# A chunked recurrence on 64x64 blocks instead of masked 128x128 blocks, and half of the output product moved ahead of the group norm

**Profile.** One profiled execution on the slowest core, in us unless ns is written; L12 is line 12 of the kernel. 1 busy time (PEld: TensorE's weight loads), 2 busy tenths in 40 slices (PEclk: granted clock), 3 DMA queues, 4 the chain that ended last, 5 costly groups with the idle time before them and its releaser, 6 DMA issues.

```text
span 1978.7 us, 25415 instructions
## 1 busy us (share of the span) xinstructions
PE 1870.6 (95%) x9406; PEld 1580.4 (80%) x9406; DVE 1549.6 (78%) x1458; ACT 1152.2 (58%) x1099; POOL 59.4 (3%) x84
## 2 busy tenths in 40 slices
PE   7989779999997899999999999999999998988998
PEld 7989767887876788888888888888888887777777
DVE  6875566888675779889798897888978886675685
ACT  5632144334464667767677676776767765564554
POOL 2000000110110000000000000000000000000000
PEclk9989599999998799999999999999999999988999
DMA  6301338997421699998999989999999993522421
GB/s 226 128 1 20 78 89 297 319 331 259 156 90 65 255 373 346 361 380 330 375 345 361 376 334 370 349 360 373 338 370 348 362 371 125 159 83 77 155 94 56
DMA packets 162265, 489.01 MB, mean 247 GB/s; under 512 B 8506, under 2 KB 13755, under 8 KB 162064
## 3 DMA queue, kind: packets, MB, share of 16 engines
q1 hardware_dynamic: 153536, 458.21, 63.7%
q0 software_dynamic: 8656, 29.82, 4.7%
HBM read 485.36 MB, written 2.62 MB: 247 GB/s over the span
## 4 chain that ended last, share of the span: by engine, by line
PE 56%; issue 9%; DVE 3%; ACT 1%; DMA 0%; POOLq 0%; POOL 0%; DVEq 0%; ACTq 0%
PE bank L1143 17%; PE bank L1145 17%; PE bank L1144 17%; PE bank L1623 2%; PE bank L1688 1%; DVE weights_at L1893 1%; PE bank L1763 0%; PE bank L1633 0%; PE bank L1634 0%; PE bank L1788 0%; DMA BIG<-in_w_in 0%; DVE x_low L1920 0%; DVE SM L2718 0%; PE bank L1138 0%; ACT weights_at L2829 0%
## 5 line engine op out<-in xcount | busy, mean ns | idle before, releaser
L2475 DVE TENSOR_TENSOR expert_weights_low<-BIG,expert_weights_high 128x2048 fp32r<-128x2048 f32 x336 | 750.6, 2288 | 57.3 <-ACT expert_weights_high L3110 57.0
L3110 ACT ACTIVATE expert_weights_high<-BIG 128x2048 fp32r<-128x2048 f32 x336 | 625.2, 1922 | 65.9 <-DMA BIG<-in_o_moe_up 40.9
L1143 PE MATMUL bank<-expert_weights_high,expert_x_high 128*128 128x512 f32 x896 | 352.1, 393 | 2.4 <-DVE expert_x_low L2540 2.3
L1145 PE MATMUL bank<-expert_weights_low,expert_x_high 128*128 128x512 f32 x896 | 349.6, 390 | 0.0
L1144 PE MATMUL bank<-expert_weights_high,expert_x_low 128*128 128x512 f32 x896 | 349.5, 390 | 0.0
L1893 DVE TENSOR_TENSOR weights_at<-BIG,weights_at 128x2048 fp32r<-128x2048 f32 (+2 forms) x100 | 219.1, 2191 | 84.9 <-ACT weights_at L2829 82.8
L2829 ACT ACTIVATE weights_at<-BIG 128x2048 fp32r<-128x2048 f32 (+2 forms) x100 | 183.6, 1836 | 174.9 <-DMA BIG<-in_e_ffn_down 39.5
L1143 PE MATMUL bank<-weights_at,x_high 128*128 128x512 f32 (+2 forms) x608 | 241.9, 398 | 19.9 <-DVE x_low L1920 7.7
L1145 PE MATMUL bank<-weights_at,x_high 128*128 128x512 f32 (+2 forms) x608 | 237.8, 391 | 0.0
L1144 PE MATMUL bank<-weights_at,x_low 128*128 128x512 f32 (+2 forms) x608 | 237.3, 390 | 0.0
L1143 PEld LDWEIGHTS bank<-expert_weights_high,expert_x_high 128*128 128x128 f32 x896 | 168.7, 188 | 37.0 <-DVE expert_x_low L2540 2.4
(11 more groups left out here) (405 smaller groups left out, 2296.8 us busy)
## 6 DMA issues: line engine op xcount, KB each, us to landing
BIG<-in_o_moe_gate SPq DMA_DIRECT2D x112, 1024.0 KB, 5.1
BIG<-in_o_moe_up SPq DMA_DIRECT2D x112, 1024.0 KB, 5.3
BIG<-in_o_moe_down SPq DMA_DIRECT2D x112, 1024.0 KB, 5.2
BIG<-in_w_ada POOLq DMA_DIRECT2D x48, 512.0 KB, 4.9
BIG<-in_w_in SPq DMA_DIRECT2D x20, 1024.0 KB, 5.0
BIG<-in_o_w_qkv SPq DMA_DIRECT2D x12, 1024.0 KB, 5.1
BIG<-in_e_w_in SPq DMA_DIRECT2D x10, 1024.0 KB, 5.1
BIG<-in_e_ffn_gate SPq DMA_DIRECT2D x10, 1024.0 KB, 5.6
```

What stands on the lines that cost most here:

```text
L1143: mm(b, high_l, high_r, start=start, stop=False, skip_group_check=not check)
L1145: last = mm(b, high_l, low_r, start=False, stop=stop, skip_group_check=not check)
L2475: tt_(E_WL[q % E_SLOTS], half(q % E_SLOTS), E_WH[q % E_SLOTS].bitcast(F32), SUB).then_inc(w_low, 1)
L3110: f(E_WH[q % E_SLOTS], half(q % E_SLOTS), ACT.Copy).then_inc(w_high, 1)
```

**Starting point.**

| | us |
|---|---|
| time, median of 3 runs (1972.89 to 1981.99) | 1977.06 |
| the profiled execution | 1980.46 |
| its span | 1978.7 |
| TensorE (PE) busy | 1870.6 (95%) |
| VectorE (DVE) busy | 1549.6 (78%) |
| ScalarE (ACT) busy | 1152.2 (58%) |

**Task.**

```python
def even_mixer(xn, ...):
    proj = xn @ w_in
    lru_x, lru_g, rw = jnp.split(proj, [LRU_WIDTH, 2 * LRU_WIDTH], axis=-1)   # LRU_WIDTH = 512
    h = rg_lru(causal_dwconv(lru_x, conv_w, conv_b), ...)
    y_lru = jax.nn.gelu(lru_g) * h
    y_rwkv = rwkv7_mixer(rw, ...)       # 8 heads of 64; ends with a group norm per head
    y = jnp.concatenate([y_lru, y_rwkv.astype(y_lru.dtype)], axis=-1)
    return y @ w_out                    # 1024 x 1024
```

**Modification.** The two chunks of a pair are no longer two corners of a masked 128x128 block. Each is a 64x64 block of its own: tokens of the pair stay in the 128 partitions, the columns are 64, and every matmul is done once for partitions 0 to 63 and once for 64 to 127. Masks and work tiles are half as wide, VectorE masks whole groups of eight blocks at once, and the state tiles hold 64 columns a head pair, so that their mask goes. The scores and the read-outs of even and odd heads go to separate banks (q = 0, 1). O takes its part from the state right after Z is issued, and is finished after dS. The output product's weight tiles come in the order of the input halves; the LRU halves of both column groups are multiplied before the wait for the group norm, the RWKV halves after the transposes, and VectorE's and ScalarE's work for them is moved to match. Elsewhere one pair of semaphore increments becomes one increment by two.

```diff
+    def in_chunk(a):
+        return np.concatenate([a[0:HALF, 0:HALF], a[HALF:, HALF:]], 0)
...
-    for c in range(2):
-        halves.over_k(("w_out", c), I["e_w_out"][0], c * BANK, BANK, ("w_out", c, TT - 1))
+    for j in range(2):
+        for c in range(2):
+            src = I["e_w_out"][0][j * W:(j + 1) * W, c * BANK:(c + 1) * BANK].rearrange("(k p) n -> p k n", p=P)
+            halves.add(("w_out", c, j), [KD // 2, BANK], src, ("w_out", c, TT - 1) if j else None)
...
-        AL = v3(R(18944, 2048), 16)
-        YI = v3(R(20992, 2048), 16)
+        AL = v3(R(18944, 1024), 16)
+        YI = v3(R(20992, 1024), 16)
...
-            for u in range(8):
-                tt, h = u // 4, u // 2 % 2
-                r = slice(64 * h, 64 * h + 64)
-                for name, src in (("AB", KB), ("CB", KT)):
-                    b = fill(pe, (name, u))
-                    for j in range(2):
-                        c = 2 * (u % 2) + j
-                        last = mm(b[:, j * T:(j + 1) * T], src[r, c, tt * P:(tt + 1) * P],
-                                  QR[r, c, :, tt * P:(tt + 1) * P], start=True, stop=True)
...
+            def head_blocks(name, tt, lhs, rhs, n):
+
+                b = [fill(pe, (name, tt, q)) for q in range(2)]
+                for c in range(4):
+                    for q in range(2):
+                        for k in range(2):
+                            r, t = slice(HALF * q, HALF * q + HALF), slice(tt * P + HALF * k, tt * P + HALF * k + HALF)
+                            last = mm(b[q][HALF * k:HALF * k + HALF, c * n:(c + 1) * n], lhs(r, c, t), rhs(r, c, t),
+                                      start=True, stop=True)
+                        if c == 3:
+                            last.then_inc(filled, 1)
...
+            chunks = [slice(0, HALF), slice(HALF, P)]
             for n, s in enumerate(LEVELS):
                 for gr in range(4):
                     pe.wait_ge(inverse_in, 4 * n + gr + 1)
                     b = fill(pe, ("U", s, gr))
                     for i in range(4):
-                        last = mm(b[:, i * P:(i + 1) * P], AM[:, 4 * gr + i, :], YI[:, 4 * gr + i, :],
-                                  start=True, stop=True)
+                        for r in chunks:
+                            last = mm(b[r, i * HALF:(i + 1) * HALF], AM[r, 4 * gr + i, :], YI[r, 4 * gr + i, :],
+                                      start=True, stop=True)
...
-                            last = mm(b[:, i * P:(i + 1) * P], lhs[:, k, :], rhs[:, k, :],
-                                      start=True, stop=True)
+                            for r in chunks:
+                                last = mm(b[r, i * HALF:(i + 1) * HALF], lhs[r, k, :], rhs[r, k, :],
+                                          start=True, stop=True)
...
+                out = [fill(pe, ("O", c, q)) for q in range(2)]
                 if c:
                     pe.wait_ge(state_ready, c)
-                    group(("Z", c), state(0))
-                    wait_taken(pe, ("Z", c))
+                    from_state([fill(pe, ("Z", c, q)) for q in range(2)], 0, True, True)
+                    from_state(out, 1, True, False)
+                    wait_taken(pe, ("Z", c, 1))
...
+            pe.wait_ge(y_low, 1)
+            w_out_half(0, 0)
+            w_out_half(1, 0)
             pe.wait_ge(gn_ready, 1)
             to_channels(("OT",), 2, ...)
-            by_token(("w_out", 0), ("w_out", 0), BANK, lambda j: pe.wait_ge(y_low, j + 1))
-            by_token(("w_out", 1), ("w_out", 1), BANK, lambda j: columns_after(j, "ffn", ("w_out", 0, 1)))
+            pe.wait_ge(y_low, 2)
+            w_out_half(0, 1)
+            w_out_half(1, 1, first_columns_after_w_out)
...
-            for u in range(4):
-                q = slice(4 * u, 4 * u + 4)
-                b = take(v, ("A", u)).rearrange("p (h t) -> p h t", h=4)
-                V(tt_(AL[:, q, :], b, bc(cst("after_same"), 1, [P, 4, P]), MUL), ev)
+            for tt in range(TT):
+                q = blocks_of(tt)
+                take(v, ("A", tt, 1))
+                x = bank[:, 2 * tt * BANK:(2 * tt + 2) * BANK].rearrange("p (q x) -> p q x", q=2)[:, :, 0:4 * HALF]
+                V.twice(tt_(AL[:, q, :].rearrange("p (q c) t -> p q c t", q=2),
+                            x.rearrange("p q (c t) -> p q c t", c=4), after, MUL), ev)
...
-                    b = take(v, ("dS", c)).rearrange("p (h t) -> p h t", h=4)
-                    V(tt_(DS, b, bc(cst("same_head"), 1, [P, 4, P]), MUL), ev)
+                    b = v3(take(v, ("dS", c))[:, 0:4 * HALF], 4)
                     if c:
-                        V(tt_(DS, DS, ST[c % 2], ADD))
+                        V(tt_(DS, b, ST[c % 2], ADD), ev)
...
                 elif c == 3:
                     lambda_difference()
+                    y_lows(0)
                     low(2)
...
-            y_lows(0)
             v.wait_ge(gn_root, 1)
             V(d.reciprocal(s_var, s_var))
             V(tt_(heads, heads, bc(s_var, 2, [P, 16, 64]), MUL), gn_ready)
+            low()
```

More of the change, by code:

```diff
@@ L74, in const_tables @@
         "same_head": same,
-        "before_same": same & (j < t),
-        "until_same": same & (j <= t),
-        "after_same": same & (j > t),
+        "before_chunk": in_chunk(j < t),
+        "until_chunk": in_chunk(j <= t),
+        "after_chunk": in_chunk(j > t),
+        "ident_chunk": in_chunk(j == t),
         "before": (j < t),
@@ L81, in const_tables @@
     for s in (1, 2, 4, 8, 16, 32):
-        parts[f"join{s}"] = (j // (2 * s) == t // (2 * s)) & (j % (2 * s) >= s) & (t % (2 * s) < s)
-    parts["join1_up"] = parts["join1"].T
+        join = (j // (2 * s) == t // (2 * s)) & (j % (2 * s) >= s) & (t % (2 * s) < s)
+        parts[f"join{s}"] = in_chunk(join)
+        if s == 1:
+            parts["join1_up"] = in_chunk(join.T)
     parts["future"] = np.concatenate([np.zeros((P, P)), np.where(t > j, MASKED, 0.0)], 1)
@@ L190, in make_plan @@
                 add(("bonus", u), "v")
-    for u in range(8):
-        add(("AB", u), "v")
-        add(("CB", u), "v")
-    for u in range(4):
-        add(("A", u), "v")
+    for tt in range(TT):
+        for at, name in enumerate(("AB", "CB")):
+            for q in range(2):
+                add((name, tt, q), "v", 4 * tt + 2 * at + q)
+    for tt in range(TT):
+        for q in range(2):
+            add(("A", tt, q), "v", 2 * tt + q)
     for u in range(4):
@@ L211, in make_plan @@
     for c in range(4):
-        if c:
-            add(("Z", c), "v")
-        add(("SA", c), "v")
+        for q in range(2 if c else 0):
+            add(("Z", c, q), "v", q)
+        add(("SA", c), "v", 2)
         if c < 3:
-            add(("dS", c), "v")
-        add(("O", c), "a")
+            add(("dS", c), "v", 3)
+        for q in range(2):
+            add(("O", c, q), "a", 4 + 2 * (c % 2) + q)
     for u in range(2):
@@ L220, in make_plan @@
     row("w_out", 0)
+    add(("w_out", 1, 0), "v")
     norm("ffn", 0)
-    row("w_out", 1)
+    add(("w_out", 1, 1), "v")
     norm("ffn", 1)
@@ L495, in __call__, with twice @@
         instruction.then_inc(sem, 1)
+        self.eng.wait_ge(sem, self.made[sem.num])
+    def twice(self, instruction, sem):
+        self.made[sem.num] = self.made.get(sem.num, 0) + 2
+        instruction.then_inc(sem, 2)
         self.eng.wait_ge(sem, self.made[sem.num])
@@ L742, in build @@
         T1, T2 = (v3(XN[:, i, :], 4) for i in range(2))
-        B1T = v3(R(12800, 2048), 16)
-        CB2 = v3(R(14848, 4096), 16)
-        AL = v3(R(18944, 2048), 16)
-        YI = v3(R(20992, 2048), 16)
[L747 to L750, removed]
+        B1T = v3(R(12800, 1024), 16)
+        CB2 = v3(R(14848, 2048), 16)
+        AL = v3(R(18944, 1024), 16)
+        YI = v3(R(20992, 1024), 16)
+        XI = v3(YT[:, 0:4, :].rearrange("p a b -> p (a b)"), 16)
+        AM = v3(R(0, 1024), 16)
+        UU = v3(XN[:, 0, :], 16)
+        ST = [v3(R(2048, 256), 4), v3(R(5632, 256), 4)]
         ZS = R(2560, 512)
@@ L755, in build @@
         GSQ = v3(R(9728, 1024), TT)
-        DS = v3(R(6144, 512), 4)
+        DS = v3(R(6144, 256), 4)
         ROWB = R(23040, BIAS_ROW)
@@ L1312, in _ @@
             pe.wait_ge(chunk_ops, 1)
-            for u in range(8):
-                tt, h = u // 4, u // 2 % 2
-                r = slice(64 * h, 64 * h + 64)
-                for name, src in (("AB", KB), ("CB", KT)):
-                    b = fill(pe, (name, u))
-                    for j in range(2):
-                        c = 2 * (u % 2) + j
-                        last = mm(b[:, j * T:(j + 1) * T], src[r, c, tt * P:(tt + 1) * P],
-                                  QR[r, c, :, tt * P:(tt + 1) * P], start=True, stop=True)
[L1323 to L1330, removed]
+            def head_blocks(name, tt, lhs, rhs, n):
+                b = [fill(pe, (name, tt, q)) for q in range(2)]
+                for c in range(4):
+                    for q in range(2):
```

(151 more changed lines are left out.)

**After the run.** The kernel now needs 2.4% less time.

The time fell from 1977.17 to 1929.19 us (medians of four runs each; 1924.2 to 1934.07 after). The ratio is 0.9757, with a 95% interval of 0.9723 to 0.9790: about 48 us, against 26 us forecast. The profiled execution after took 1928.52 us, its span 1926.7 us; the span before was 1978.7 us.

The account below looks back on a forecast made before the run. The prediction took one chain of TensorE and VectorE, with nothing overlapping, to bound the first 270 us. Inverse 2, masks 6, chunks 11 and output product 7 sum to 26 us: 1977 becomes 1951 us, between 1925 and 1980.

Parts of the forecast that it names:

- The failed step: Inverse: double the passes on 64-column blocks, each taking half, keep a level near 11 us; 2 us saved over the stage.
- side branch: Inverse: blocks in opposite corners of the array work at the same time, giving 15 us more and 1936 us in all.
- the output product's 7 us: Output product: half, 48 matmuls, moves into TensorE's 10.33 us group-norm wait; a new wait appears behind; net 7 us.
- the other terms: Terms besides the output product: inverse 2 us, the masks before it 6 us, chunks 11 us.
- The masks: Before the inverse: masks shrink and about nine 0.69 us operations go, saving 6 us.
- The chunks: Chunks at half clock: 64 passes become 96 at about half each, 15.2 to 11.4 us a chunk; 11 us counted.
- The way to the other side: Inverse: 64-column passes cost nearly as much, or the clock falls to half; 10 us more per level, about 2000 us.

**Why the prediction was right in direction and too small.**

**The main cause.** The change made the kernel 48 us faster mainly because TensorE's passes (two make one float32 matmul) on 64x64 blocks cost a quarter of what they cost on 128x128 blocks, and not half. The three stages in which such passes do TensorE's work, the inverse, the value products and the chunks, became 42 us shorter; the stage of the scores and masks gave another 13 us. Before, a float32 pass took 0.112 us; after, it takes 0.030 us where blocks in opposite corners of the array come by turns, and 0.059 us where all blocks lie in one corner. In the triangular inverse, twice as many passes therefore keep TensorE busy for about half the time (29.0 us instead of 53.4), and the stage went from 53.6 to 32.7 us. With every matmul of the inverse issued twice and nothing else changed, the stage took 54.0 us and the kernel 1945.42 us, so the gain of the inverse is shown to hang on the pass price. For the chunks the same cause is read from the traces and was tested only in part.

**The failed step** is the sentence that passes on 64-column blocks take half, so that a level of the inverse (one of its five doubling steps) stays near 11 us and the inverse gives 2 us. Half is right for one corner of the array, the 64 rows and 64 columns that one block takes up. By turns the corners work at the same time, which halves it again: a level took 6.77 us. The prediction named this as a side branch worth 15 us in the inverse and 1936 us in all; the inverse gave 21 us, about 1 us of it because its first 4 us no longer ran at a clock of 0.62. The measured 1929.19 us lies near the low end of its range of 1925 to 1980 us, below even that branch. That the sum of 26 us was no further off is in part luck: the output product's 7 us did not come, while the other terms, put at 19 us, gave 53 us, and the value products, which had no term, 2.4 us more. That the corners overlap is shown by their order: with all stages run one corner after the other, blocks and masks unchanged, the 192 score passes took 10.58 instead of 4.91 us and the kernel 1940.5 us. Grouping the inverse alone made its stage 2.5 us longer and left the whole time at 1930.63 us, within the spread of the change, because the engine still overlaps the seam of two runs; how much of the gain would be left with no overlap at all was not measured. As an estimate from the one-corner price of 0.059 us, a level's 192 passes would need 11.3 us, so the inverse would have gained about nothing, as forecast. The Trainium skill's "TensorEngine Tiling (Array Packing)", section Key Properties, says that different tiles can run weight loads and matmuls in parallel; the traces agree (0.030 against 0.059 us).

**The masks** were put at 6 us and gave 13.2, from first score to first U. The prediction counted only the operations behind the A blocks (about 14.5 to 7.7 us of VectorE) and left out the masks of the score blocks, which went from 24 operations in 13.2 us to 6 in 5.7 us. That the narrower masks made most of this gain, and not the cheaper score passes, is read from the traces and not shown by a run of its own; with the corners one after the other the score passes took 5.7 us more and the stage only 2.9 us more.

**The chunks** were put at 11 us and gave 18.8. The forecast of half clock was right (0.53 before, 0.56 after), and so was the forecast that VectorE's work between the chunks would keep some of the gain back (it is now busy for 24.31 us, TensorE for 23.44); the pass was mis-sized again. At half clock 32 passes by turns take 1.97 us, 0.054 each once the last one's length (0.31) is taken off, where the prediction's sum had 0.12. No run takes the 18.8 us apart: with the chunks' passes run one corner after the other the stage still took only 43.2 us, and how much the cheaper passes, the narrower vector operations and the earlier start of O's state part each gave stays open.

**The value products** were not in the sum: 64 passes in 7.4 us became 128 in 3.9, a gain of 2.4 us in the stage from the same cause.

**The output product** was put at 7 us, for moving half of it into the wait for the group norm, and gave about nothing: 1.0 to 1.5 us in the traces, none in the time. Putting its old order back left the time at 1929.9 us; moving it alone, without the blocks, left the kernel at 1977.93 us against 1976.34. The moved half takes 13.3 us at a clock of 0.78, ends 2.5 us after the group norm's result, and then TensorE waits 7.01 us for the transposed half and starts it at the half clock. The old order had worked on the first half of the sum exactly in that wait. The prediction saw the new wait but not that it nearly cancels the old one. The stretch from the end of the recurrence to the SwiGLU product as a whole became 1.4 us longer, since the blocks bring the recurrence's end forward while VectorE's two weight splits (4.62 us) still stand ahead of the group norm: the group norm began 3.7 us after the last O was copied out, where before it began at once.

**The way to the other side**, in which thinner work lets the clock fall to half in the inverse, did not come: the clock there stayed at 1.00. But it is near. With VectorE's and ScalarE's work in the inverse lengthened to what it was before, and the cheap matmuls kept, TensorE idled 1.52 us before some groups, the granted clock fell (0.71 and 0.61 in two windows of 5 us) in the middle of every second level, and the stage took 47.9 us. So the inverse's gain needed both halves of the change: cheap passes, shown by doubling them, and narrow vector work, which alone bought nothing.

**What to carry to other kernels.**

When a masked block wastes most of its area, price the smaller block by two factors, its column count and whether neighbouring instructions land in different corners of the array, and order the loop so that they do. When one engine's share of a tight ring falls to half, the other engine's work becomes the pace at once, so shrink both. Before moving work into a wait, ask what used to fill the next wait.

**What the runs showed of the hardware.**

TensorE does not finish one corner's run before it starts the next corner's: with runs of eight passes the records of two groups alternate at the seam, and a pass took 0.036 us; with runs of 16 (the value products) 0.049 us (6.2/127); in one corner alone 0.059 us; by turns 0.030 us.

With all four corners in turn, four passes go for the price of one: in the trace after the change the score passes start in groups of four, one for each corner, every 0.109 us where 128 columns stream through and mostly every 0.058 us where 64 do. In one corner alone a single pass starts every 0.109 and 0.059 us. The 192 passes took 4.91 us.

A pass whose weight block has 64 rows but 128 columns cost as much as a full one (0.115 against 0.112 us); with 64 rows and 64 columns it cost 0.059 us.

The two corners of U write different partitions of one PSUM bank (PSUM is the memory that takes TensorE's results), and still ran at 0.030 us a pass, half of the 0.059 us of one corner. The Trainium skill's "TensorEngine Tiling (Array Packing)", section Restrictions and Gotchas, says that different row tiles cannot access the same bank simultaneously; this case's runs show no cost of it, and the measurement decides.

With the vector work of the inverse lengthened, TensorE was idle 1.52 us before two groups in a row and the granted clock then fell from 1.00 to 0.71 and 0.61 in the next two windows of 5 us; in the change itself, with gaps of 0.69 us once a level, it stayed at 1.00.
